# A mixer layer on eight cores: the first convolution tap on VectorE in place of ScalarE

**Trace summary.** The page is one execution under the profiler, slowest core; times in us unless marked ns, Lnnn a source line. Parts: engine busy times, 40 slices in busy tenths (PEclk is TensorE's granted clock), DMA queues, the critical chain, the costliest instruction groups (busy, mean ns, idle before and its releaser), DMA issues.

```text
span 682.4 us, 7518 instructions; the slowest of 8 cores (674.5 to 682.4 us)
## 1 busy us (share of the span) xinstructions
PE 507.6 (74%) x2498; PEld 241.1 (35%) x2498; DVE 474.0 (69%) x449; ACT 385.2 (56%) x382; POOL 72.1 (11%) x108
## 2 busy tenths in 40 slices
PE   1223999998947948957967866966966944999994
PEld 0122545543513513523523422422422411444441
DVE  1112799870589789589689689689689686476555
ACT  2214666437777777786785895795795760122111
POOL 3002133121100110000000000000000000010000
PEclk9996999999979978878877979879879885999998
DMA  8999973024232219313311412312200296167432
GB/s 148 184 208 257 203 177 32 0 39 45 18 30 22 50 17 153 56 16 30 56 15 17 69 16 27 59 15 28 50 1 0 81 226 188 53 225 215 155 116 100
DMA packets 55014, 57.98 MB, mean 85 GB/s; under 512 B 40128, under 2 KB 40128, under 8 KB 54976
## 3 DMA queue, kind: packets, MB, share of 16 engines
q0 software_dynamic: 43888, 22.29, 27.5%
q1 hardware_dynamic: 11088, 35.21, 15.2%
HBM read 67.71 MB, written 12.06 MB: 117 GB/s over the span
## 4 chain that ended last, share of the span: by engine, by line
PE 43%; DVE 19%; issue 12%; ACT 11%; DMA 11%; another core or an unknown queue 2%; DVEq 0%; ACTq 0%; POOL 0%; POOLq 0%
PE ps L786 14%; PE ps L742 13%; PE ps L721 7%; DVE xc L481 6%; DMA adaW<-ada_w 6%; DVE ti L494 5%; DMA xmT<-w_out 5%; PE ps L772 4%; ACT ti L368 3%; DVE ps L536 3%; ACT tr L368 2%; ACT sp L347 2%; PE ps L799 2%; DVE ti L500 2%
## 5 line engine op out<-in xcount | busy, mean ns | idle before, releaser
L742 PE MATMUL ps<-xmT,wr 128*128 128x512 bf16 x768 | 205.9, 427 | 45.6 <-DVE xc L481 38.8
L742 PEld LDWEIGHTS ps<-xmT,wr 128*128 128x128 bf16 x768 | 81.1, 107 | 160.2 <-issue 92.3
L481 DVE SCALAR_TENSOR_TENSOR xc<-ps,par,xc 128x770 f32<-128x770 f32 x72 | 72.8, 1019 | 21.0 <-ACT xc L322 15.6
L772 PE MATMUL ps<-xcb,wg 128*128 128x512 bf16 (+1 forms) x160 | 43.6, 372 | 46.1 <-DVE xcb L488 24.4
L368 ACT ACTIVATE tr<-ps,der 128x1024 f32<-128x1024 f32 (+1 forms) x48 | 41.1, 899 | 47.8 <-DVE ti L500 38.7
L731 PE MATMUL ps<-xmT,wr 128*128 128x388 bf16 x384 | 64.9, 327 | 0.0
L531 DVE TENSOR_TENSOR gub<-gub,sp 128x1024 f32<-128x1024 f32 x16 | 19.6, 1226 | 62.9 <-ACT sp L347 62.9
L786 PE MATMUL ps<-W,V 128*128 128x512 bf16 x256 | 59.3, 379 | 0.2 <-DVE tr L688 0.2
L240 POOL DMA_DIRECT2D wr<-w_in x32 | 28.2, 881 | 294.6 <-PE ps L742 247.1
L721 PE MATMUL ps<-W,xmT 128*128 128x512 bf16 x256 | 57.7, 384 | 1.1 <-DVE Bt L588 0.7
L786 PE MATMUL ps<-xmT 128*128 128x512 bf16 x160 | 41.9, 394 | 19.0 <-DMA xmT<-w_out 19.0
(11 more groups left out here) (90 smaller groups left out, 687.0 us busy)
## 6 DMA issues: line engine op xcount, KB each, us to landing
xin<-x SPq DMA_DIRECT2D x16, 512.0 KB, 11.6
wr<-w_in POOLq DMA_DIRECT2D x32, 256.0 KB, 4.5
out<-tr SPq DMA_DIRECT2D x16, 512.0 KB, 3.0
adaW<-ada_w POOLq DMA_DIRECT2D x3, 2048.0 KB, 36.4
gub<-x SPq DMA_DIRECT2D x8, 512.0 KB, 4.7
a<-x SPq DMA_DIRECT2D x8, 512.0 KB, 5.0
yspill<-ystg SPq DMA_DIRECT2D x6, 512.0 KB, 2.6
xmT<-yspill SPq DMA_DIRECT2D x5, 512.0 KB, 15.1
```

Source lines behind the costliest of these rows:

```text
L481: e.scalar_tensor_tensor(out=xcp, in0=src[:, :, tp:tp + 385], scalar=par[:, P_CW + h * 4 + tp:P_CW + h * 4 + tp + 1], in1=xcp, op0=ALU.mul ...
L742: m = e.matmul(pslice(c + b * 512, 512), lhsT=wr[:, slot * 1024 + k * 128:slot * 1024 + (k + 1) * 128], rhs=xmT[:, k * XP + o:k * XP + o + ...
L772: m = e.matmul(pslice(c + q0 - c0, q1 - q0), lhsT=wg2[:, wo:wo + 128], rhs=xcb[:, q0:q1], start=True, stop=True)
```

**Old kernel.**

| what | value |
|---|---|
| median of 3 timed runs | 700.77 us (684.92 to 702.67) |
| profiled execution | 683.97 us, span of its slowest core 682.4 us |
| PE busy | 507.6 us (74%) |
| VectorE (DVE) busy | 474.0 us (69%) |
| ScalarE (ACT) busy | 385.2 us (56%) |
| chain that ended last, by engine | PE 43%, DVE 19%, issue 12%, ACT 11%, DMA 11% |
| convolution taps on VectorE (L481), 72 | 72.8 us busy, 21.0 us idle before them, 15.6 of it ended by ScalarE's taps |
| taps on ScalarE (L322), 24 | median 982 ns |

**Task.**

```python
def short_conv(xa, w, b):            # width 4, one column of padding on the left
    L = xa.shape[1]
    xp = jnp.pad(xa, ((0, 0), (CONV_PAD_LEFT, CONV_WIDTH - 1 - CONV_PAD_LEFT), (0, 0)))
    y = xp[:, 0:L] * w[0]
    for k in range(1, CONV_WIDTH):
        y = y + xp[:, k:k + L] * w[k]
    return y + b
...
def rglru_direction(xc, h0, wa, ba, wx, bx, lam, reverse):
    ...
    r = sigmoid(einsum(xh, wa) + ba); i = sigmoid(einsum(xh, wx) + bx)
    log_a = -LRU_C * r * jax.nn.softplus(-lam)
    a = jnp.exp(log_a)
    u = jnp.sqrt(-jnp.expm1(2.0 * log_a)) * (i * xc)
    # h[t] = a[t] * h[t-1] + u[t], scanned forward or backward
...
xa_x, ga_x, u_x, v_x, gb_x = split_proj(project(x, sh_x, sc_x, norm_g, w_in))
xc_x = short_conv(xa_x, conv_w, conv_b)
y_l, _, _ = rglru_bidir(xc_x, hf_c, hb_c, *lru_p)
y_s = chunk_sgu(gelu(u_x), gelu(v_x), sgu_ln_g, sgu_ln_b, sgu_w, sgu_b, n_chunks)
x_new = x + g_x * mixer_out(y_l, ga_x, y_s, gb_x, w_out)
```

**Change tried.** The tap with weight 1 and the bias is made by VectorE, by a `tensor_scalar` out of the PSUM pair, ahead of the three taps that add to it. ScalarE's taps and their semaphore are gone. The counts of the convolution's semaphore go from 9 to 12 per head, and the other instructions and the order of the PSUM pairs stay.

```diff
--- before.py
+++ after.py
@@ -135,8 +135,8 @@
         d_out = [sem("d_out%d" % i) for i in range(4)]
         g_idz, g_ident, g_ones, g_negh, g_pad, g_rstd, g_vrs, g_ors = [sem(n) for n in (
             "g_idz", "g_ident", "g_ones", "g_negh", "g_pad", "g_rstd", "g_vrs", "g_ors")]
-        a_cs, a_e1, a_sp, a_ssq, a_xm, a_gv, a_tap, a_u, a_gb, a_ga, a_gate, a_a, a_a2, a_sq, a_osq = [sem(n) for n in (
-            "a_cs", "a_e1", "a_sp", "a_ssq", "a_xm", "a_gv", "a_tap", "a_u", "a_gb", "a_ga", "a_gate", "a_a", "a_a2", "a_sq", "a_osq")]
+        a_cs, a_e1, a_sp, a_ssq, a_xm, a_gv, a_u, a_gb, a_ga, a_gate, a_a, a_a2, a_sq, a_osq = [sem(n) for n in (
+            "a_cs", "a_e1", "a_sp", "a_ssq", "a_xm", "a_gv", "a_u", "a_gb", "a_ga", "a_gate", "a_a", "a_a2", "a_sq", "a_osq")]
         v_cst, v_csb, v_mod, v_gm, v_ms, v_xs, v_xm, v_gx, v_bt, v_bst, v_mv, v_ve, v_vh = [sem(n) for n in (
             "v_cst", "v_csb", "v_mod", "v_gm", "v_ms", "v_xs", "v_xm", "v_gx", "v_bt", "v_bst", "v_mv", "v_ve", "v_vh")]
         v_cv, v_xcb, v_w, v_u, v_h, v_hs, v_y, v_gg, v_mx, v_fin, v_og, v_ox, v_oms, v_of = [sem(n) for n in (
@@ -173,7 +173,7 @@
             last[p] = x
 
         def freed_by(kind, h, i):
-            return {"v": (a_gv, h + 1), "bt": (v_bt, 8), "gx": (v_gx, 1), "xa": (v_cv, 9 * h + 3 * i + 3), "u": (a_u, 2 * h + i + 1),
+            return {"v": (a_gv, h + 1), "bt": (v_bt, 8), "gx": (v_gx, 1), "xa": (v_cv, 12 * h + 4 * i + 4), "u": (a_u, 2 * h + i + 1),
                     "gb": (a_gb, 2 * h + i + 1), "ga": (a_ga, 2 * h + i + 1), "mix": (v_fin, 2 * h + i + 1), "g": (a_gate, 12 * h + i + 1)}[kind]
 
         def fpair(kind, h, i):
@@ -314,15 +314,6 @@
             e.tensor_tensor(out=st3[:, so + 15:so + 16], in0=st3[:, so + 14:so + 15], in1=der[:, Q_NEGH:Q_NEGH + 1], op=ALU.pow).then_inc(g_vrs)
 
 
-        def act_tap(e, h, i):
-            f0 = fpair("xa", h, i)
-            e.wait_ge(p_xa, 3 * h + i + 1)
-            if h >= 1 and i == 0:
-                e.wait_ge(v_w, 2 * h)
-            e.activation(out=xc[:, 770 * i:770 * i + 770].rearrange("p (b n) -> p b n", n=385),
-                         in_=pslice(f0, 1024).rearrange("p (b n) -> p b n", n=512)[:, :, 1:386], func=AF.Identity,
-                         scale=par[:, P_CW + h * 4 + 1:P_CW + h * 4 + 2], bias=par[:, P_CB + h:P_CB + h + 1]).then_inc(a_tap)
-
         def act_v(e, n):
             e.wait_ge(p_v, n + 1)
             if n >= 4:
@@ -422,11 +413,6 @@
             for g in range(9):
                 if g >= 2:
                     act_v(e, 2 * g - 3)
-                if g == 5:
-                    e.wait_ge(d_conv, 32)
-                    act_tap(e, 0, 0)
-                if g == 7:
-                    act_tap(e, 0, 1)
                 if g <= 6:
                     act_sq(e, 2 * g + 4)
                     act_sq(e, 2 * g + 5)
@@ -435,7 +421,6 @@
                 if g >= 1:
                     act_v(e, 2 * g - 2)
             act_v(e, 15)
-            act_tap(e, 0, 2)
             e.wait_ge(p_gx, 1)
             e.wait_ge(v_cst, 4)
             e.wait_ge(v_vh, 16)
@@ -457,14 +442,8 @@
                 for d in range(2):
                     act_a(e, h, d)
                     act_a2(e, h, d)
-                if h < 7:
-                    act_tap(e, h + 1, 0)
                 act_root(e, h, 0)
-                if h < 7:
-                    act_tap(e, h + 1, 1)
                 act_root(e, h, 1)
-                if h < 7:
-                    act_tap(e, h + 1, 2)
             for tg in range(16):
                 so = 64 + (tg % 4) * 4
                 e.wait_ge(v_ox, tg + 1)
@@ -474,15 +453,18 @@
         def dve_conv(e, h, i):
             xcp = xc[:, 770 * i:770 * i + 770].rearrange("p (b n) -> p b n", n=385)
             src = pslice(fpair("xa", h, i), 1024).rearrange("p (b n) -> p b n", n=512)
-            e.wait_ge(a_tap, 3 * h + i + 1)
+            e.wait_ge(p_xa, 3 * h + i + 1)
+            if h >= 1 and i == 0:
+                e.wait_ge(v_w, 2 * h)
+            e.tensor_scalar(out=xcp, in0=src[:, :, 1:386], scalar1=par[:, P_CW + h * 4 + 1:P_CW + h * 4 + 2],
+                            scalar2=par[:, P_CB + h:P_CB + h + 1], op0=ALU.mult, op1=ALU.add).then_inc(v_cv)
             for j, tp in enumerate((0, 2, 3)):
-                if j > 0:
-                    e.wait_ge(v_cv, 9 * h + 3 * i + j)
+                e.wait_ge(v_cv, 12 * h + 4 * i + j + 1)
                 e.scalar_tensor_tensor(out=xcp, in0=src[:, :, tp:tp + 385], scalar=par[:, P_CW + h * 4 + tp:P_CW + h * 4 + tp + 1], in1=xcp,
                                        op0=ALU.mult, op1=ALU.add).then_inc(v_cv)
 
         def dve_cast(e, h):
-            e.wait_ge(v_cv, 9 * h + 9)
+            e.wait_ge(v_cv, 12 * h + 12)
             if h >= 1:
                 e.wait_ge(p_gate, 12 * h)
             e.tensor_copy(out=xcb[:, 0:NV], in_=xc[:, 0:NV]).then_inc(v_xcb)
@@ -490,7 +472,7 @@
         def dve_w(e, s):
             ti = tis[s % 4]
             e.wait_ge(a_gate, 12 * (s // 2) + 9 + 3 * (s % 2))
-            e.wait_ge(v_cv, 9 * (s // 2) + 9)
+            e.wait_ge(v_cv, 12 * (s // 2) + 12)
             e.scalar_tensor_tensor(out=ti[:, 0:NV], in0=ti[:, 0:NV], scalar=1.0, in1=xc[:, 0:NV], op0=ALU.add, op1=ALU.mult).then_inc(v_w)
 
         def dve_u(e, s):
```

**Outcome.** Run time went up by 2.3%.

The changed kernel took 701.39 us (median of 4 runs, 697.83 to 715.74); the kernel before now has a median of 692.85 us over its 4 runs. The ratio is 1.0232, interval 1.0181 to 1.0283. Repeated on another chip beside the experiments it was 698.44 to 685.63 us, 1.0192 (1.0175 to 1.0209), 12.8 us. The 700.77 us from which the prediction started is the median of three runs, two of which fell into a slower state of the chip; the ratios leave such runs out.

The account below looks back on a forecast made before the run. The prediction took VectorE to bound the changed stretch of each head: 3.4 us added less 2.2 us of waits, 1.2 us per head, about 8.5 us in seven heads on the 700.77 us median, so 709 us, between 690 and 715.

Parts of the forecast that it names:

- The convolution's time on VectorE moves the end: Once per head: ScalarE's Tanh and PE wait for VectorE, so what the convolution takes on VectorE moves the end.
- ScalarE's freed time frees nothing: ScalarE's three taps per head, 0.98 us each, go, but ScalarE idles 5 us before its Tanh.
- Net 1.2 us a head, 8.5 us in seven: Heads after the first: three added VectorE taps, 3.4 us per head, less two removed waits, 2.2 us.
- The doubt named for it: Strongest way to no loss: one-source VectorE taps of about 0.6 us make added and removed time equal, about 700 us.
- The first head is about neutral: First head's pieces, in the projection phase: the tap moves, its length stays, so about no change.
- The absolute time, 709 us: Whole kernel: 8.5 us added to the 700.77 us median gives about 709 us.
- the 2% within which the prediction saw 0.77: Whole kernel: chance 0.77 for a time within 2% of before, 0.05 for faster, 0.18 for slower.

**Why the prediction was right in direction and short in size.**

The main cause of the loss is the tap's own time on VectorE, in the stretch of each head that VectorE alone bounds. A tap out of PSUM takes 1.07 us there and 0.10 to 0.11 to the next instruction; three taps add 3.54 us a turn, and the two waits for ScalarE that they remove were 1.20 + 1.03 = 2.23 us. The difference, 1.31 us, is all but 0.03 of what the stretch from the w products to the first u product grew by in a turn (18.43 to 19.77 us). Over seven turns this stretch grew by 8.9 us on the mean of the cores; the kernel lost 12.8 us on its slowest core. With the taps of heads 1 to 7 alone on VectorE the kernel took 1.0145 of its time before, and with an extra cast of 1.16 us in place of the taps, ScalarE's taps kept, 1.0134. So it is VectorE's time that counts, not which instruction takes it. The rest of the loss is head 0's: with its taps alone on VectorE the kernel took 1.0075.

- **"The convolution's time on VectorE moves the end": right, both ways.** With one tap of the changed kernel left out in heads 1 to 7 the seven stretches lost 23.2 us and the kernel went to 0.9833 of before, 24.9 us under the changed one.
- **"ScalarE's freed time frees nothing": right.** ScalarE lost 22.2 us of busy time, and its wait ahead of the Tanh of a head grew from 5.4 to 10.5 us.
- **"Net 1.2 us a head, 8.5 us in seven": right, measured 8.9.** The tap was taken at 1.02 us and is 1.07. The doubt named for it, a tap of about 0.6 us such as one-source work out of SBUF reaches (773 ns for 1024 columns), did not come true: 1.07 us for 770 columns. The Trainium skill, VectorE: DVE Perf Modes, section "Why PSUM operands drop a tier", says that a source in PSUM keeps 32-bit work at one element per cycle. The trace agrees that it is slow: 1.39 ns a column, against 0.75 for the one-source work out of SBUF.
- **"The first head is about neutral": wrong, and the mis-sized term.** It was put at nothing, because "the tap moves, its length stays". Moving head 0's taps alone made the kernel 1.0075 of before, 5.1 us. In the projection phase, which holds head 0's convolution, ScalarE had made these taps while VectorE was at work on the transposed input and the statistics, so no wait of VectorE went when the taps came to it: each of the three pieces took 1.16 to 1.19 us longer there, 3.54 us in all, PE's waits for the pairs of two of them grew from 0.43 us to 1.62 + 0.93, and the head loop began 3.4 us later. The remaining part, 2.5 us on the mean of the cores, came in loop turns whose instructions were as before and goes with a lower granted clock: on one core the same 145 matmuls of a turn took 28.4 us at 0.95 in the kernel before and 31.0 at 0.85 with head 0's taps moved. That this came with head 0's taps is measured, why is open.
- **The absolute time, 709 us, was too high** because it was built on the 700.77 us median; 8.5 us on the 685.63 us that the kernel before took beside the experiments would have been 694, and 698.44 was measured. The bare increase, 8.5 for 12.8 us, was too small by the head 0 term. That 709 came near the first 701.39 us is in part luck: a base 15 us too high and an increase too small offset each other, and the range, 690 to 715, would have held the 692.85 us of no change as well. The measured ratios, 1.0232 and 1.0192, lie on both sides of the 2% within which the prediction saw 0.77.
- **A cause that looked right and was not.** In the changed kernel PE stands longer ahead of the gate products (4.7 against 3.5 us on the mean) and in most turns starts them at the 1.2 GHz level, 1.87 us for four matmuls against 1.02. The Trainium skill, TensorE: Matmul & The Clock Gate, section "HAM oscillation — how this bites in real kernels", describes such restarts at half rate behind waits. The rows agree on the restart, though not on one that goes by the wait's length alone: in the kernel before, a start behind 3.99 us was fast and one behind 2.95 us slow. And the restart had no price here. With an extra cast in the kernel before, in place of the moved taps, it is the same, and the rest of the head's turn gave it back (31 u and gb products in 7.07 against 8.64 us): the seven stretches behind the convolution took 230.6 us with the cast and without it. With extra matmuls in the wait of the changed kernel about half of the starts were fast again, and the kernel took as long (1.0184 against 1.0192).

**What to carry to other kernels.**

Before work is moved to the engine that sets the pace, to spare it a wait, set the whole cost of the moved work, its gap to the next dependent instruction with it, against the wait: here 3.54 us came for 2.23. Price every place where the moved code runs: the one head that lay in another phase, in which no wait of that engine went with the move, cost 1.0075 by itself, against 1.0145 for the seven in the loop. And when a slow restart of PE shows up beside a loss, follow the whole turn before it is charged: the low clock may only have changed its place.

**What was not expected of the hardware.**

Turns of one loop with the same instructions took 31.6 to 34.6 us from the u product to the next w products, by where the lower granted clock fell. How long PE had stood did not settle at which level it started again; core 7 of the kernel before:

```profile
256.45 1.02 PE L772 MATMUL ps<-xcb,wg 128*128 128x512 bf16 x4 [3.99 <-DVE xcb L488]
309.48 1.87 PE L772 MATMUL ps<-xcb,wg 128*128 128x512 bf16 x4 [2.95 <-DVE xcb L488]
```

Twelve extra matmuls per head, which cut PE's mean wait from 4.7 to 2.1 us, brought these four products to the higher level in 27 of 52 turns, where there had been none, and the kernel was no faster. And a one-source instruction out of PSUM, 1.07 us for 770 columns, is no faster than the two-source one beside it, 1.02 us.
